# A fused two-layer decoder step: two units of the cache compression run in pieces between later norms, and the layer norm begins two units sooner

**Profile.** How to read it: one execution, slowest core, us unless ns; L and a number is a source line. 1 busy time by engine, 2 the same in 40 slices (tenths; PEclk the granted TensorE clock), 3 DMA queues, 4 the chain that set the end, 5 groups by cost and what they waited for, 6 DMA issues and landing times.

```text
span 1767.0 us, 31043 instructions
## 1 busy us (share of the span) xinstructions
PE 1687.0 (95%) x13335; PEld 1575.5 (89%) x13335; DVE 753.2 (43%) x1101; ACT 621.1 (35%) x968; POOL 604.1 (34%) x286
## 2 busy tenths in 40 slices
PE   6999999899999999998999878999799999999998
PEld 6998879799999999997999545668799999999988
DVE  4999953520212112265054757884340111312252
ACT  4211145432322223244222446875343231413232
POOL 3551322233333333322342003665324343333312
PEclk9999999899999999998999998999999999999999
DMA  7229703133322222121336881001212222122212
GB/s 255 80 93 163 240 1 144 72 113 126 131 109 76 93 72 96 48 96 66 91 95 194 290 275 49 2 1 62 96 49 72 80 88 96 72 96 72 84 60 78
DMA packets 61338, 180.07 MB, mean 102 GB/s; under 512 B 22914, under 2 KB 23826, under 8 KB 47314
## 3 DMA queue, kind: packets, MB, share of 16 engines
q1 hardware_dynamic: 60530, 177.18, 30.2%
q10 hardware_dynamic: 128, 0.88, 0.3%
q0 software_dynamic: 544, 0.03, 0.0%
HBM read 167.02 MB, written 16.45 MB: 104 GB/s over the span
## 4 chain that ended last, share of the span: by engine, by line
PE 76%; DVE 15%; ACT 3%; issue 2%; SPq 1%; DMA 1%; POOL 1%; ACTq 0%; DVEq 0%; POOLq 0%
PE ps L691 21%; PE ps L693 21%; PE ps L692 21%; DVE ps L1655 8%; PE ps L1090 2%; PE ps L1080 2%; PE ps L813 2%; PE ps L1107 2%; DVE big L1637 1%; POOL w_lo L615 1%; PE ps L926 1%; DVE hb L1541 1%; ACT w_hi L1147 1%; SPq L531 1%; DVE x L1604 1%
## 5 line engine op out<-in xcount | busy, mean ns | idle before, releaser
L615 POOL TENSOR_TENSOR w_lo<-w_raw,w_hi 128x2048 fp32r<-128x2048 f32 x98 | 453.3, 4626 | 853.5 <-ACT w_hi L1147 853.5
L691 PE MATMUL ps<-ha,w_hi 128*128 128x288 f32 x1920 | 572.4, 298 | 16.5 <-DVE hb L1612 9.1
L692 PE MATMUL ps<-hb,w_hi 128*128 128x288 f32 x1920 | 569.0, 296 | 0.0
L693 PE MATMUL ps<-ha,w_lo 128*128 128x288 f32 x1920 | 568.7, 296 | 0.0
L691 PEld LDWEIGHTS ps<-ha,w_hi 128*128 128x128 f32 x1920 | 363.2, 189 | 23.7 <-issue 17.7
L693 PEld LDWEIGHTS ps<-ha,w_lo 128*128 128x128 f32 x1920 | 363.8, 189 | 0.0
L692 PEld LDWEIGHTS ps<-hb,w_hi 128*128 128x128 f32 x1920 | 363.7, 189 | 0.0
L691 PE MATMUL ps<-hid_hi,w_hi 128*128 128x288 f32 x1024 | 301.8, 295 | 0.0
L693 PE MATMUL ps<-hid_hi,w_lo 128*128 128x288 f32 x1024 | 301.7, 295 | 0.0
L692 PE MATMUL ps<-hid_lo,w_hi 128*128 128x288 f32 x1024 | 301.6, 295 | 0.0
L1147 ACT ACTIVATE w_hi<-w_raw 128x2048 fp32r<-128x2048 f32 x98 | 186.9, 1907 | 174.7 <-PE ps L693 165.1
(11 more groups left out here) (250 smaller groups left out, 1985.0 us busy)
## 6 DMA issues: line engine op xcount, KB each, us to landing
w_raw<-in_w SPq DMA_DIRECT2D x98, 1024.0 KB, 4.8
ring<-in_sel_pages SPq DMA_DIRECT2D x64, 256.0 KB, 3.8
ring<-in_cmp_pages SPq DMA_DIRECT2D x40, 256.0 KB, 4.3
attn_t<-in_win SPq DMA_DIRECT2D x16, 512.0 KB, 7.1
cmp_hb<-in_cmp_pages SPq DMA_DIRECT2D x16, 256.0 KB, 4.3
x<-in_x SPq DMA_DIRECT2D x4, 576.0 KB, 5.9
out_y<-x SPq DMA_DIRECT2D x8, 288.0 KB, 2.1
big<-in_cmp_pages SPq DMA_DIRECT2D x8, 256.0 KB, 4.0
```

The lines of the kernel that those rows point to most:

```text
L615: nc.gpsimd.tensor_tensor(w_lo[j % 2][:, :], w_raw[:, k, :], w_hi[j % 2][:, :].bitcast(F32), ALU.subtract).then_inc(w_ready, 1)
L691: nc.tensor.matmul(to, wh, chunk(hi, k, a * HT, HT), start=k == 0, stop=False)
L692: nc.tensor.matmul(to, wh, chunk(lo, k, a * HT, HT), start=False, stop=False)
L693: return nc.tensor.matmul(to, wl, chunk(hi, k, a * HT, HT), start=False, stop=k == C - 1)
```

**Timings so far.**

- median of 3 runs: 1775.17 us (1772.66 to 1778.82)
- profiled execution: 1768.82 us, span 1767.0 us
- mean granted TensorE clock: 0.984 of full
- busy: TensorE, its weight loads: 1687.0 us (95%), 1575.5 us (89%)
- busy: VectorE, ScalarE, GpSimd: 753.2 us (43%), 621.1 us (35%), 604.1 us (34%)
- chain that ended last: TensorE 76%, VectorE 15%, ScalarE 3%
- DMA: 180.07 MB, mean 102 GB/s

**Task.**

```python
def rms_norm(x, g):
    x32 = x.astype(jnp.float32)
    y = x32 * lax.rsqrt(jnp.mean(x32 * x32, axis=-1, keepdims=True) + EPS)
    return (y * g.astype(jnp.float32)).astype(x.dtype)
...
    y = lax.conv_general_dilated(ext, w_dw[:, None, :].astype(u.dtype), (1,), 'VALID', ...) + b_dw
    y = jax.nn.silu(layer_norm(y, ln_g, ln_b))
    return y @ w_pw2 + b_pw2, ext[:, -(CONV_W - 1):]
...
def compress(k, pe, w1, w2):            # of the cached keys and, with other weights, values
    ...
    a = jnp.einsum('bnsgd,sdh->bngh', chunks, w1[:STRIDE])
    b = jnp.einsum('bnsgd,sdh->bngh', chunks, w1[STRIDE:])
    c = jnp.einsum('ld,ldh->h', pe, w1)
    hid = jax.nn.silu(a[:, :-1] + b[:, 1:] + c)
    return jnp.einsum('bngh,hd->bngd', hid, w2)
...
        # run(), one layer:
        h = rms_norm(x, norm_g[i, 0])
        m = ...                         # layer 0: the convolution module; layer 1: attention
        x = x + rms_norm(m, norm_g[i, 1])
        f = squared_relu_mlp(rms_norm(x, norm_g[i, 2]), w_ff1[i], w_ff2[i])
        x = x + rms_norm(f, norm_g[i, 3])
        gate = jax.nn.sigmoid(x @ w_ple_gate[i] + b_ple_gate[i])
        x = x + gate * (p[i] @ w_ple[i])
```

**Modification.** Units 14 and 15, value and then key of the last sequence, leave the stretch between pw1 and pw2 (`NOW` is 14). Each is run later by `late_steps` in three pieces around `stats` and `spread` of a norm: unit 14 between pw2 and up00, unit 15 between gate0 and q, after its pages have been loaded a second time. Their weights come by a new load each, their second products after up00 and after q, their results to DRAM by stores of their own. The statistics of the layer norm stand four steps into unit 13, its spread ten steps in. The core of the diff (left out: sizes of buffers, addresses, semaphores, the places of the second products):

```diff
@@ -116,6 +116,8 @@
+        if _s == "gate0" and _i == 3:
+            BLOCKS.append(("cmp_pages", NB))
@@ -129,13 +131,15 @@
 
 
 
-UNITS = [(b, v) for b in range(NB - 3) for v in range(2)] + [(b, v) for v in range(2) for b in range(NB - 3, NB)]
-UNIT_BANK = [(2, 0, 1, 3)[u % 4] for u in range(2 * NB)]
-UNIT_BANK[2 * NB - 3], UNIT_BANK[2 * NB - 1] = 3, 0
-OUT_BANK = [4 + u % 2 for u in range(2 * NB - 1)] + [1]
-LAST_K = UNITS.index((NB - 1, 0)) + 1
+UNITS = ([(b, v) for b in range(NB - 3) for v in range(2)] + [(b, v) for v in range(2) for b in range(NB - 3, NB - 1)]
+         + [(NB - 1, 1), (NB - 1, 0)])
+NOW = 2 * (NB - 1)
+UNIT_BANK = [(2, 0, 1, 3)[u % 4] for u in range(NOW)] + [7, 2 * ((FIRST["q"] + 2) % 3)]
+OUT_BANK = [4 + u % 2 for u in range(NOW - 1)] + [1, 7, 7]
+OUT_AT = [0] * NOW + [256, 0]
+LAST_K = UNITS.index((NB - 2, 0)) + 1
 UNITS_OF = [UNITS.index((b, 1)) + 1 for b in range(NB)]
-CMP_AT = ["ring", "ring", "ring", "hb", "ring", "ring", "hb", "conv_in"]
+CMP_AT = ["ring", "ring", "ring", "hb", "ring", "ring", "hb", "conv_in", "hid_lo"]
 
 
 RAW, SPLIT, RING = 0, 2 * WB, 6 * WB
...
@@ -526,6 +537,8 @@
                         sp.wait_ge(conv_done, 5)
                         sp.wait_ge(sample_conv, 5)
                         sp.wait_ge(conv_stored, 16 * (1 + C))
+                    elif row == NB:
+                        sp.wait_ge(tile_done, FIRST["down03"] + C)
                 if src.endswith("pages"):
                     for j, page in enumerate(numbers):
                         sp.dma_start(to[:, j * 512:(j + 1) * 512],
@@ -557,9 +570,17 @@
                     for m in range(C):
                         sp.dma_start(out["conv_s"][:, m], sample_rows(m)[:, :, DT:]).then_inc(conv_stored, 16)
                 if (src, row) == ("cmp_pages", NB - 1):
-                    sp.wait_ge(w2_out, 2 * NB)
-                    sp.dma_start(k_kept, k_staged).then_inc(cmp_stored, 16)
-                    sp.dma_start(v_kept, v_staged).then_inc(cmp_stored, 16)
+                    sp.wait_ge(sample_conv, C)
+                    sp.dma_start(w1_late[:, :, :], ext["w1"][:, 1]).then_inc(w1_late_in, 16)
+                    sp.wait_ge(w2_out, NOW)
+                    sp.dma_start(k_kept[:, 0:NB - 1, :], k_staged[:, 0:NB - 1, :]).then_inc(cmp_stored, 16)
+                    sp.dma_start(v_kept[:, 0:3, :], v_staged[:, 0:3, :]).then_inc(cmp_stored, 16)
+                    sp.dma_start(v_kept[0:64, 3, :], v_staged[0:64, 3, :]).then_inc(cmp_stored, 16)
+                if (src, row) == ("cmp_pages", NB):
+                    sp.dma_start(w1_late[:, :, :], ext["w1"][:, 0]).then_inc(w1_late_in, 16)
+                if (src, row) == ("w", W_OF["up02"]):
+                    sp.wait_ge(w2_out, NOW + 1)
+                    sp.dma_start(v_kept[64:128, 3, :], v_late[64:128, :]).then_inc(cmp_stored, 16)
                 if src == "w" and row % 2 == 1 and 0 <= row - W_OF["up00"] < 2 * NB:
                     b = (row - W_OF["up00"]) // 2
                     sp.dma_start(out["win"][b], ext["win"][b]).then_inc(stored, 16)
...
@@ -714,7 +735,9 @@
                     last.then_inc(sq_summed, 1)
                 for m in range(2, dict((s[0], s[1]) for s in STAGES)[stage]):
                     if m == 2 and beside is not None:
-                        pe.wait_ge(w2_out, 2 * NB)
+                        pe.wait_ge(w2_out, NOW)
+                    if m == 2 and after_unit is not None:
+                        pe.wait_ge(hid_ready, after_unit + 1)
                     if m % 2 == 0:
                         pe.wait_ge(w_ready, W_OF[stage] + m // 2 + 1)
                     slot_free(FIRST[stage] + m)
@@ -722,6 +745,7 @@
                         for k in range(C):
                             last = products(m, k, a)
                         if norm is not None and (m, a) == (2, 0):
+                            pe.wait_ge(hid_ready, NOW + 1)
                             spread(norm)
                     last.then_inc(tile_done, 1)
 
@@ -747,6 +771,9 @@
             def mlp(layer):
                 for n in range(Q4):
                     dense(f"up{layer}{n}", MLP_NORM[layer] if n == 0 else None)
+                    if (layer, n) == (0, 0):
+                        pe.wait_ge(scale_ready, 1)
+                        compress_out(NOW)
                     dense(f"down{layer}{n}")
 
             def square_sums(src, first, end):
@@ -773,6 +800,8 @@
             def spread(n):
 
                 pe.wait_ge(rstd_ready, n + 1)
+                if n == 4:
+                    pe.wait_ge(w2_out, NOW + 1)
                 if n in (2, 6):
                     slot_free(FIRST["up00" if n == 2 else "up10"] + 2)
                 for i in (0, 2, 1, 3):
@@ -794,6 +823,23 @@
                     last = nc.tensor.matmul(ps[:, 3 - 2 * v, 0:1], w[:, j, :], par[:, lo + 16 * v + j:lo + 16 * v + j + 1],
                                             start=j == 0, stop=j == 15)
                 last.then_inc(c_mm, 1)
+
+            def late_steps(u, first, last):
+
+                b, v = UNITS[u]
+                i = u - NOW
+                if first == 0:
+                    block_there(B_OF["cmp_pages", b + i])
+                    pe.wait_ge(w1_late_in, 16 * (i + 1))
+                    if i == 1:
+                        slot_free(FIRST["q"] + 2)
+                chunks = cmp_pages_at(b + i).rearrange("p (k n) -> p k n", n=64)
+                for j in range(first, last):
+                    half, at = j // 8, 32 * v + 4 * (j % 8)
+                    done = nc.tensor.matmul(ps[:, UNIT_BANK[u], 0:252], w1_late[:, j, :],
+                                            chunks[:, half:half + 63, at:at + 4], start=j == 0, stop=j == 15)
+                if last == 16:
+                    done.then_inc(cmp_mm, 1)
 
             def compress(u):
 
@@ -805,10 +851,12 @@
                     pe.wait_ge(hid_ready, max([p for p in range(u) if UNIT_BANK[p] == UNIT_BANK[u]]) + 1)
                 w, chunks = (w1_k, w1_v)[v], cmp_pages_at(b).rearrange("p (k n) -> p k n", n=64)
                 for half in range(2):
-                    if half == 1 and u == 2 * NB - 1:
-                        compress_out(u - 1)
-                        spread(1)
                     for j in range(8):
+                        if (u, half, j) == (NOW - 1, 0, 4):
+                            stats(1)
+                        elif (u, half, j) == (NOW - 1, 1, 2):
+                            compress_out(u - 1)
+                            spread(1)
                         at = 32 * v + 4 * j
                         last = nc.tensor.matmul(ps[:, UNIT_BANK[u], 0:252], w[:, 8 * half + j, :],
                                                 chunks[:, half:half + 63, at:at + 4], start=half + j == 0, stop=half + j == 8)
...
@@ -846,27 +895,32 @@
                                                 start=i == 0, stop=i == len(LATE))
                 last.then_inc(mean_ready, 1)
 
-            for u in range(2 * NB):
+            for u in range(NOW):
                 if u < 2:
                     c_column(u)
                 compress(u)
-                if 1 <= u < 2 * NB - 1:
+                if 1 <= u < NOW - 1:
                     compress_out(u - 1)
-                if u == 2 * NB - 5:
+                if u == LAST_K - 1:
                     mean()
-                if u == 2 * NB - 2:
-                    stats(1)
-            pe.wait_ge(hid_ready, 2 * NB - 1)
-            pe.wait_ge(w2_out, 2 * NB - 1)
-            dense("pw2", beside=lambda: compress_out(2 * NB - 1))
+            pe.wait_ge(hid_ready, NOW - 1)
+            pe.wait_ge(w2_out, NOW - 1)
+            dense("pw2", beside=lambda: compress_out(NOW - 1))
+            late_steps(NOW, 0, 5)
             stats(2)
+            late_steps(NOW, 5, 8)
             spread(2)
+            late_steps(NOW, 8, 16)
             mlp(0)
             ple(0, 4)
             dense("gate0")
+            late_steps(NOW + 1, 0, 7)
             stats(5)
+            late_steps(NOW + 1, 7, 10)
             spread(5)
-            dense("q")
+            late_steps(NOW + 1, 10, 16)
+            dense("q", after_unit=NOW + 1)
+            compress_out(NOW + 1)
             dense("kv_cmp")
             dense("k_rot")
 
@@ -1185,6 +1239,8 @@
                                          scale=pcol("norm_g", C * (2 + 4 * layer) + k)).then_inc(hi_ready, 1)
                     square(n, k, x[:, k, :])
                 std(n)
+                if layer == 0:
+                    hid_silu(NOW)
                 split_weight(W_OF[f"up{layer}0"] + 2)
 
             def square(n, m, src):
@@ -1230,6 +1286,9 @@
                         act.wait_ge(dve_freed, FREED[FIRST[f"up{layer}{n}"] + m][1])
                         nc.scalar.activation(raw(name, m), raw(name, m), ACT.Square).then_inc(hid_squared, 1)
                         hi_part(name, m, raw(name, m), (hid_squared, C * (Q4 * layer + n) + m + 1))
+                    if (layer, n) == (0, 0):
```

(61 more changed lines are left out.)

**Predicted.** TensorE was taken to bound the stretch before pw2, then the norm on VectorE. Stretch 12.5, less second products 1.8, plus warm clock 3, less overrun 0.3, gave 13.4 us won: 1762 us, between 1756 and 1769 us.

**After the run.** Faster: a run takes 0.55% less time than it did.

The changed kernel took 1766.51 us (median of 7 runs, 1762.66 to 1767.33) beside 1775.17 us: a ratio of 0.9945 (95% interval 0.9933 to 0.9958), 8.7 us faster, where 13.4 us had been forecast. The profiled execution took 1762.66 us, its span is 1760.9 us.

The account below looks back on a forecast made before the run.

Parts of the forecast that it names:

- The norm as the new limit: Between mean and pw2: VectorE's fifteen passes take 10.7 us, statistics at about 242 us, TensorE waits some 2 us.
- The second products on the path: After up00 and q: the moved units' second products return to the path, about 1.2 and 0.6 us, 1.8 us lost.
- The pieces fit their gaps: Ahead of up00 and q: a unit in pieces, 7.1 us, fits each norm's gap, the second barely.
- The 0.3 us by which the second was to overrun: Gap between gate0 and q: unit 15's pieces perhaps exceed it by 0.3 us.
- the 3 us for a warm clock: Both gaps: busy TensorE keeps its clock up, shortening the spread and speeding next products; 1.5 us won a gap.
- ScalarE's added work sits behind long products: ScalarE, for the moved units: its added work is hidden behind long products; no cost was put in the sum.
- the first term: Stretch from mean to pw2: two units of 14.1 us leave, pw2 begins at about 250.5 us, 12.5 us won.

**Why the prediction was right in direction and range, and its gain too large.**

**The main cause of the gain.** Two units of the compression left the stretch between the convolution and pw2, where TensorE had set the end. From the mean's second half to the last tile of pw2 the changed kernel took 74.2 us and the kernel before 87.5 us, 13.3 us less; a second trace of the changed kernel gave 74.2 us again. With both units left out altogether the stretch took 75.3 us, part of it with TensorE at the half clock, and the kernel 1760.7 us, a ratio of 0.9913 (0.9886 to 0.994). By time the changed kernel was 8.7 us faster (1775.17 to 1766.51 us), inside the forecast of 1756 to 1769 us; the gain of 13.4 us that was forecast did not come.

**The norm as the new limit** was forecast: VectorE's fifteen passes bring the statistics at about 242 us, TensorE waits some 2 us, pw2 begins 12.5 us sooner. This held. TensorE waited 2.1 us, the statistics ran at 244.0 us, and pw2's first product came 12.4 us sooner, counted from the mean (21.2 against 33.6 us). Another 0.9 us, which was not forecast, was won inside pw2: its second group of products began 1.95 us behind the first, and before the change 2.87 us behind, where TensorE waited for VectorE. The start times were some 2 us later than forecast because the mean was 1.9 us late in that execution; a kernel that is the same as the one before up to there was late by as much (231.82 us), so that is not of the change.

**The second products on the path**, forecast at 1.2 us after up00 and 0.6 us after q, were right for the first and too dear for the second. The first took 1.17 us, and from pw2's last tile to gate0's the changed kernel took 1.0 us more than the one before and 1.2 us more than the one before with its gaps filled. After q TensorE waits for a weight split in any case: from the copies after q to the tile that this split releases it was 12.7 us (867.65 to 880.35 us), and 12.6 us before (875.52 to 888.11 us).

**The pieces fit their gaps**: the granted clock stayed at 1.0 in both (305 to 316 and 800 to 810 us), and the spread took 0.76 to 0.79 us. The 0.3 us by which the second was to overrun did not come: q's first product began 9.6 us behind gate0's last tile (800.54 to 810.12 us), before the change 10.1 us (810.95 to 821.03 us).

**The first step that failed is the 3 us for a warm clock**, 1.5 us in each gap for a shorter spread and for next products at full speed. The clock did stay up, but what follows the gaps does not wait for TensorE. Ahead of up00 VectorE's first addition ends 0.6 us after GpSimd's subtraction for the next weight block, whether the spread took 1.36 or 0.79 us: 10.2 us from pw2's last tile to the first low half in the kernel before, in the changed one and in the kernel before with its gaps filled by idle products. In q the third tile waits for its weight block to be split, 1.9 us on ScalarE and 4.6 us on GpSimd behind the norm's last chunk, so that the slow first products had been hidden. With the gaps filled and nothing else changed, the way from pw2's last tile to the end of q was 1.0 us shorter, not 3 (0.2 us of it ahead of gate0's last tile, 0.7 us behind it; one trace of each); by time that kernel's ratio was 0.999 (0.9975 to 1.0006), which alone would not decide.

**The second step that failed is the sentence that ScalarE's added work sits behind long products.** For the unit ahead of up00 no wait was seen; for the one ahead of q it is wrong. Its Silu, with 1.28 us of table load and 0.47 us, stood ahead of that very split. TensorE rested 3.5 us ahead of q's third tile; with the Silu moved behind the split 1.8 us, with two more tables ahead of it 6.5 us. After the rest it ran 13 products in 3.2 us at the half clock, where at 0.134 us each they take 1.7 us. From gate0's last tile to the end of q the changed kernel took 2.5 us more than the one before.

**The sum as the traces have it:** 13.3 us won, 1.0 and 2.5 us given back, 9.8 us from the mean to the end of q. The terms close: 13.3 us, less 1.2 us for the second product, plus 1.0 us for the warm clock, less 1.75 us for the Silu and 1.5 us for the half clock behind it. The forecast had 12.5 - 1.8 + 3 - 0.3 = 13.4 us (its own times, 263.2 and 250.5 us, give 12.7 for the first term): the stretch right within 1 us, what came behind it wrong by some 4 us. By time the difference was 8.7 us (1775.17 to 1766.51 us) and in a second set 10.5 us (1774.31 to 1763.81 us). That 9.8 us lies between them is in part luck: the two profiled executions as a whole differ by 6.1 us, since the changed one came 1.9 us later to the mean and took 1.8 us more behind q.

**What stays open.** With the Silu behind the split the median was 1759.6 us, 4.2 and 6.9 us below the two medians of the changed kernel; the traces show 1.7 us of it ahead of the end of q, and 1.8 us behind it (891.5 us from the copies after q to the end, against 893.3 and 893.4 us in the two traces of the changed kernel), where the kernels do the same work. The intervals of the ratios (0.9892 to 0.9935 against 0.9922 to 0.9946) meet, and all but the 1.7 us is not explained.

**What to carry to other kernels.**

Work moved off the path into a gap brings its helpers along: before pricing it, list what the other engines must do for it in program order, and look at which of their later instructions had no slack; here 1.75 us of Silu ahead of a split with no slack cost all of itself and a cold start. On this evidence a warmer or faster engine pays only if the next stage waits for that engine: read what ends last in front of the stage (here a GpSimd subtraction and a weight split) before giving the clock a price. A gain that vanishes is best found with marks on the chain at stage ends, since whole times that spread by several microseconds cannot tell terms of one.

**What the runs showed of the hardware that was not expected.**

Some hundredths of a microsecond went with 4.3 us. VectorE's last pass of the convolution, over 64 columns, took 0.25 us in the kernel before, where GpSimd's subtraction of a weight block began 0.08 us behind it. It took 4.57 us with the two units left out and 4.58 us with two tables added on ScalarE, where the subtraction began 0.03 and 0.04 us behind it. The mean of the layer norm then waited, and TensorE came back at the half clock (2.26 us for the mean's second half in place of 1.13 us). By the recorded starts VectorE was first in all three, so the starts alone do not say which engine has to wait; no run moved one of them to try it. Whether this makes up the spread of the kernel before (1769.2 to 1781.6 us over its runs) was not tried.

After a rest of 1.8 us ahead of q's third tile, in the kernel with the Silu moved behind the split, TensorE went on with products of full speed and fell to 0.24 us a product about 1.6 us later. Other rests of that length left the granted clock at 1.0: 1.74 us ahead of the same tile in the kernel before with its gaps filled (837 to 845 us), and 2.1 us ahead of the statistics in the changed kernel (244 to 253 us). So the length of a rest alone did not tell what the clock would do.
